# Turn between two sweeps re-packed: recurrence steps side by side, matmuls of the last Fourier stage apart from their evictions

### Which function is being tuned?

```python
xa, ga, u, v, f = mix_in(h, mod, norm_g[l, 1], w_in[l])          # 512 + 512 + 256 + 256 + 256 columns
y_lru = hf + hb                # bidirectional recurrence over conv(xa), h = a*h + b, both directions over all tokens
y_a = y_lru * gelu(ga)
y_b = gmlp_chunk(gelu(u), gelu(v), ws, bs)                        # 128-token chunks
y_c = fourier_mix(f)                                              # real part of a 2-D DFT over positions and channels
h = h + mod[..., 5, :] * (concatenate([y_a, y_b, y_c]) @ w_out)
h = ffn_sublayer(h, mod, 6, norm_g[l, 2], ffn_w_gu[l, 1], ffn_w_down[l, 1])
```

### Which lines change?

Four things move; the arithmetic is the same. (1) In a recurrence job, the product with the gate branch (`prod`) is a step of its own, emitted one job later. (2) The last block's `ga0` projection goes into the first run, the job steps are cut at other places, nearly all of them come before or within the first 62% of `fourier_a`, and the latent gMLP (`gl`) goes to 60 to 90% of it. `ft_last`, the load of the fourth Fourier operand, comes at 75% of the second run. (3) The previous block's gMLP results (`gp`) go through the `sg` buffers at every other step (`wide`), not through `yb` alone. (4) `fourier_b` returns its matmuls and its evictions as two lists, and for the last two k-blocks the evictions are emitted after the normalisation.

```diff
-        def gmlp_steps(sb, l, into=None):
+        def gmlp_steps(sb, l, into=None, wide=False):
...
-                        q = st["yb"]
-                        st["yb"] = 1 - q
-                        P.op("dve", lambda e: e.tensor_tensor(yb[q][:, 0:n], tm[:, 0:n], uS[:, j, off:off + n], ALU.mult),
-                             reads=[R_tm, R_u[j]], writes=[R_yb[q]])
-                        P.dma("sp", ybg[j, :, tok:tok + n], yb[q][:, 0:n], reads=[R_yb[q]],
-                              writes=[R_ybg[k] for k in blocks_of(tok, n)], key=f"ybs{q}", group=("yg", l))
+                        if wide:
+                            q = st["ost"]
+                            st["ost"] = (q + 1) % 3
+                            o, ro = ost[q], R_sg[q]
+                        else:
+                            q = st["yb"]
+                            st["yb"] = 1 - q
+                            o, ro = yb[q], R_yb[q]
+                        P.op("dve", lambda e: e.tensor_tensor(o[:, 0:n], tm[:, 0:n], uS[:, j, off:off + n], ALU.mult),
+                             reads=[R_tm, R_u[j]], writes=[ro])
+                        P.dma("sp", ybg[j, :, tok:tok + n], o[:, 0:n], reads=[ro],
+                              writes=[R_ybg[k] for k in blocks_of(tok, n)], key="ys" + ro.name, group=("yg", l))
...
+                if mode == "y":
+                    prod()
+
+            def prod():
+                Sl, R_l = bl[2]
                 nx, col = arg
                 P.op("pool", lambda e: e.tensor_tensor(NT[nx][:, cc, col:col + nl], Sl[:, 0:nl], ggaL[q][:, 0:nl], ALU.mult),
                      reads=R_l + rg, writes=[R_NT[nx][cc]])
 
             g = [lambda p=p, o=o, m=m: gates(p, o, m) for p in parts for (o, m) in split(p[2])]
-            return {"load": load, "load2": load2, "cast": cast, "gates": g, "decay": decay, "root": root, "fin": fin}
+            return {"load": load, "load2": load2, "cast": cast, "gates": g, "decay": decay, "root": root, "fin": fin, "prod": prod}
...
                     out += conv[k + 2]
                 if k + 1 < n:
                     out += jobs[k + 1]["gates"]
-                out += [jobs[k]["load2"], jobs[k]["root"], jobs[k]["fin"]]
+                out.append(jobs[k]["load2"])
+                if k:
+                    out.append(jobs[k - 1]["prod"])
+                out += [jobs[k]["root"], jobs[k]["fin"]]
                 if k + 1 < n:
                     out.append(jobs[k + 1]["decay"])
+                else:
+                    out.append(jobs[k]["prod"])
             return out
...
         def fourier_b(l, kb, ny, c0):
 
             desc0 = c0["ctx"]
-
-            def step(j):
+            box = {}
+
+            def mm(j):
                 if "t" not in dg_box:
                     dg_box["t"], ap_, dg_box["r"] = acquire(("dg", l))
                     dg_box["v"] = ap_[:, 0:1536].rearrange("p (a b) -> p a b", b=128)
                 dg, R_dg = dg_box["v"], dg_box["r"]
-                offc = c0["subs"][-1][0]
-                dst, R_dst = NT[ny][:, 6 + j, :], R_NT[ny][6 + j]
                 bank = nb()
+                box[j] = (bank, None)
...
                     return ins
                 rd = [x for r in range(4) for im in range(2) for x in eo_res((r * 2 + im) * 4 + j * 2 + kb % 2)]
                 P.op("pe", emit, reads=rd + [R_dg], writes=[R_ps[bank]])
-                tok = CTX + 512 * kb
-                n = 512
                 if kb == 3:
 
                     mid = na()
...
                     if j == 1:
                         ring.release(dg_box["t"])
                         dg_box.clear()
+                    box[j] = (bank, mid)
+
+            def post(j):
+                offc = c0["subs"][-1][0]
+                dst, R_dst = NT[ny][:, 6 + j, :], R_NT[ny][6 + j]
+                bank, mid = box[j]
+                tok = CTX + 512 * kb
+                n = 512
+                if kb == 3:
                     o, ro = (tm.bitcast(BF16), [R_tm]) if j == 0 else (ybb, R_yb)
                     P.op("act", lambda e: e.activation(o[:, 512:513], PS[mid][:, 0:1], AF.Copy), reads=[R_ps[mid]], writes=ro)
                     n = 513
...
                 tokm = CTX + L - (512 * kb + 511)
                 P.dma("sp", ybf[j, :, tokm:tokm + m], ost[q2][:, 0:m], reads=[R_sg[q2]],
                       writes=[R_ybf[k] for k in blocks_of(tokm, m)], key="fo" + R_sg[q2].name, group=("yf", l))
-            return [lambda j=j: step(j) for j in range(2)]
+            return [lambda j=j: mm(j) for j in range(2)], [lambda j=j: post(j) for j in range(2)]
...
             def ft_last():
                 ft[qorder[3]] = ft_load(qorder[3], n2, 3)
             gp = gmlp_steps(prev, l)
+            gp = [g for x in zip(gp[0::2], gmlp_steps(prev, l, wide=True)[1::2]) for g in x]
             gl = gmlp_steps(lsb, l, into=(ny, offC))
-            nls = 12
-            seq = rest5["f"] + rest["ga1"] + rest["v"]
-            run(seq, spread(lsteps[:2], 0.0, 0.1), spread(lsteps[2:5], 0.5, 1.0))
+            seq = rest5["f"] + rest["ga1"] + rest5["ga0"] + rest["v"]
+            run(seq, spread(lsteps[:2], 0.0, 0.02), spread(lsteps[2:6], 0.34, 0.6), spread(lsteps[6:10], 0.7, 1.0))
             ft_first()
-            run(rest5["ga0"] + rest5["ga1"] + [lambda: None] + rest5["u"] + rest5["v"],
-                spread(gp, 0.0, 0.55), spread(lsteps[5:nls], 0.0, 1.0))
-            ft_last()
+            run(rest5["ga1"] + rest5["u"] + rest5["v"],
+                spread(gp, 0.0, 0.24), spread(lsteps[10:19], 0.0, 1.0), [(0.75, ft_last)])
             load_y(c0sb, ny, True)
             load_h(c0sb, slot, "h")
-            lsteps = lsteps[nls:]
-            na_ = int(len(lsteps) * 0.75)
-            run(fourier_a(l, ft, qorder), spread(gl, 0.1, 0.4), spread(lsteps[:na_], 0.0, 1.0))
-            run(fourier_b(l, 0, ny, c0sb) + fourier_b(l, 1, ny, c0sb), spread(lsteps[na_:], 0.0, 0.8))
+            run(fourier_a(l, ft, qorder), spread(gl, 0.6, 0.9), spread(lsteps[19:], 0.0, 0.62))
+            for kb in (0, 1):
+                mm, post = fourier_b(l, kb, ny, c0sb)
+                for f in mm + post:
+                    f()
             if len(sbc) > 1:
                 jobs1 = second_jobs(l, dC, sbc[1], ny, na)
                 for f in lru_pre(jobs1):
                     f()
             run(wout_units(c0sb, slot, l, ny))
             nst = norm_steps(c0sb, slot, l, 2, nx, "mix")
-            fb2 = fourier_b(l, 2, ny, c0sb) + fourier_b(l, 3, ny, c0sb)
-            run(fb2, [(0.25, nst[0])], spread(nst[1:], 0.3, 1.0))
+            mm2, post2 = fourier_b(l, 2, ny, c0sb)
+            mm3, post3 = fourier_b(l, 3, ny, c0sb)
+            for f in [mm2[0], nst[0], mm2[1], mm3[0], mm3[1]] + nst[1:] + post2 + post3:
+                f()
             n1, n2 = nx, ny
```

### Where does the old version spend its time?

One profiled execution on the slowest core, in us unless ns is written; L12 is line 12 of the kernel. 1 busy time (PEld: TensorE's weight loads), 2 busy tenths in 40 slices (PEclk: granted clock), 3 DMA queues, 4 the chain that ended last, 5 costly groups with the idle time before them and its releaser, 6 DMA issues.

```text
span 5204.6 us, 85805 instructions; the slowest of 8 cores (5157.1 to 5204.6 us)
## 1 busy us (share of the span) xinstructions
PE 4827.4 (93%) x29137; PEld 2776.5 (53%) x29137; DVE 2107.6 (40%) x3165; ACT 1629.3 (31%) x2569; POOL 1149.6 (22%) x1083
## 2 busy tenths in 40 slices
PE   5988999999869899899999999999997789999998
PEld 3554555555435555555545655566644335555553
DVE  2226454545454423333222354434455453543422
ACT  2223332423444221222112243423334532332312
POOL 1313131312121212212111231312111231231210
PEclk9999999999989999999999999999998899999999
DMA  9974788877657867767467666766555544534534
GB/s 203 204 175 144 187 219 209 218 191 220 206 159 194 221 187 210 200 193 212 131 193 190 182 189 192 201 184 180 162 185 193 171 141 146 172 127 154 165 103 153
DMA packets 358024, 945.16 MB, mean 182 GB/s; under 512 B 38880, under 2 KB 117088, under 8 KB 350432
## 3 DMA queue, kind: packets, MB, share of 16 engines
q1 hardware_dynamic: 302880, 819.85, 49.4%
q0 software_dynamic: 54720, 119.82, 14.9%
HBM read 858.21 MB, written 201.12 MB: 204 GB/s over the span
## 4 chain that ended last, share of the span: by engine, by line
PE 69%; DMA 14%; DVE 7%; issue 4%; ACT 3%; POOL 1%; SPq 1%; DVEq 0%; ACTq 0%; POOLq 0%
PE ps L964 38%; PE ps L1014 18%; PE ps L1057 5%; DMA wgu_s<-arena 5%; PE ps L1612 4%; DMA arena<-wgu_h 2%; DMA wdn_s<-arena 2%; PE ps L1079 2%; DMA arena<-wgu_s 2%; DVE arena L1332 1%; DVE arena L1328 1%; SPq L117 1%; DVE arena L1336 1%; DVE arena L1201 1%; DMA arena<-fS 1%
## 5 line engine op out<-in xcount | busy, mean ns | idle before, releaser
L964 PE MATMUL ps<-arena 128*128 128x384 bf16 (+2 forms) x15136 | 2627.2, 335 | 107.1 <-DMA arena<-wgu_s 37.0
L964 PEld LDWEIGHTS ps<-arena 128*128 128x128 bf16 x15136 | 1483.7, 99 | 1203.1 <-issue 159.3
L1014 PE MATMUL ps<-arena 128*128 128x384 bf16 (+2 forms) x7568 | 1353.7, 341 | 28.4 <-ACT arena L1298 11.7
L975 DVE TENSOR_TENSOR arena<-arena,ps 128x384 bf16<-128x384 bf16 (+2 forms) x946 | 532.3, 569 | 1804.6 <-PE ps L964 1373.6
L1014 PEld LDWEIGHTS ps<-arena 128*128 128x128 bf16 x7568 | 755.0, 100 | 603.7 <-issue 64.0
L973 ACT ACTIVATE arena<-ps 128x384 bf16<-128x384 f32 (+2 forms) x946 | 468.5, 501 | 1507.4 <-PE ps L964 1405.1
L874 POOL TENSOR_TENSOR arena<-arena 128x768 f32<-128x768 f32 (+2 forms) x287 | 504.6, 1758 | 1194.0 <-ACT arena L872 1162.1
L872 ACT ACTIVATE arena<-arena 128x768 f32<-128x768 f32 (+1 forms) x287 | 228.3, 795 | 903.7 <-DVE arena L1021 517.6
L1021 DVE SCALAR_TENSOR_TENSOR arena<-ps,arena 128x384 f32<-128x384 f32 (+2 forms) x344 | 215.9, 630 | 608.7 <-PE ps L1014 519.2
L924 POOL TENSOR_SCALAR arena<-arena 128x768 bf16<-128x768 f32 (+2 forms) x252 | 267.4, 1061 | 575.7 <-DVE arena L917 549.0
L917 DVE TENSOR_TENSOR arena<-arena 128x768 f32<-128x768 f32 (+2 forms) x296 | 296.1, 1007 | 91.7 <-POOL arena L924 66.8
(11 more groups left out here) (116 smaller groups left out, 2476.8 us busy)
## 6 DMA issues: line engine op xcount, KB each, us to landing
arena<-wgu_s SPq DMA_DIRECT2D x506, 512.0 KB, 4.7
arena<-wdn_s SPq DMA_DIRECT2D x368, 352.0 KB, 3.6
arena<-wmod_h POOLq DMA_DIRECT2D x72, 512.0 KB, 9.4
hB<-arena SPq DMA_DIRECT2D x24, 1536.0 KB, 9.6
arena<-hB SPq DMA_DIRECT2D x24, 1536.0 KB, 10.4
arena<-win_s SPq DMA_DIRECT2D x66, 512.0 KB, 4.5
arena<-wgu_h POOLq DMA_DIRECT2D x132, 256.0 KB, 6.2
wgu_s<-arena SPq DMA_DIRECT2D x132, 256.0 KB, 5.3
```

The source lines that it names most:

```text
L964: ins = e.matmul(ps[:, 0:n], ap[:, kc * 256 + u * 128:kc * 256 + u * 128 + 128], NT[nx][:, kc, off:off + n], start=(kc == 0), stop=(kc == ...
L975: P.op("dve", lambda e: e.tensor_tensor(hid[:, j, off:off + n], sg[q][:, 0:n], PS[banks[1]][:, 0:n], ALU.mult), reads=[R_sg[q], R_ps[banks ...
L1014: ins = e.matmul(ps[:, 0:n], ap[:, jj * 128:jj * 128 + 128], hid[:, j, off:off + n], start=(j == 0), stop=(j == JC - 1))
```

### How long did it take before?

| what | value |
|---|---|
| median of 3 runs | 5196.2 us (5188.27, 5196.2, 5831.97) |
| the profiled execution: time / span of its slowest core | 5206.26 us / 5204.6 us |
| busy in that span: TensorE (PE) / VectorE (DVE) / ScalarE (ACT) / GpSimd (POOL) | 93% / 40% / 31% / 22% |
| granted TensorE clock, mean over the cores of each die | 0.964 / 0.972 |
| turn of layer 0, 1420 to 1480 us: PE / DVE / ACT busy, granted clock | 38.62 / 36.79 / 30.51 us of 60, 0.86 |
| turn of layer 0, 1480 to 1498 us: PE / DVE / ACT busy, granted clock | 6.80 / 13.31 / 9.37 us of 18, 0.76 |
| turn of layer 1, 4040 to 4080 us: PE / DVE / ACT busy, granted clock | 25.23 / 24.04 / 17.48 us of 40, 0.83 |

### Did it help?

Faster: a run takes 0.55% less time than it did.

The changed kernel takes 5165.77 us against 5196.2 us (medians); the ratio is 0.9945, 95% interval 0.9926 to 0.9965. Executions in which some cores showed a clearly lower granted clock are left out of all ratios and of the medians given with the experiments, and such cores out of the milestones. The profiled execution after has a span of 5164.2 us on its slowest core; the mean over its eight cores is 5148.4 us (5183.9 us before). TensorE is busy 93% of it, as before, and VectorE 41% (40%).

The account below looks back on a forecast made before the run. TensorE, fed in program order, sets the pace, with 86.9 us of waits on the path. Savings of 8, 13, 12 and 10 us sum to 43 us off 5196.2 us, so 5153 us, range 5122 to 5186.

Parts of the forecast that it names:

- four waits of TensorE in the turn: Second FFN's normalised input, gates' PSUM bank, last recurrence product, last Fourier operand; 86.9 us over both layers.
- Recurrence before the output projection: Output projection's wait for the last recurrence product: recurrence should finish before the Fourier stage's first half; 12 off 23.6 us.
- Fourier load and gates: Earlier last Fourier load: 8 off 11.9 us; gMLP steps behind all gate matmuls: net 13 off 26.9 us.
- End of the turn: Wait before the second FFN: last Fourier evictions after the normalisation let its chain run unbroken; 10 off 24.5 us.
- main risk: Gates packed into the first Fourier units stall TensorE on VectorE's scans, say 15 us more per layer; about 5225 us.

### Why was the prediction right, and where its terms were not?

The forecast was 5153 us with a range of 5122 to 5186 us and no change beyond 2%; the kernel took 5165.77 us. It took four waits of TensorE in the turn, in each of the two layers, and put a saving on each. The direction and the bound were right: all eight waits together were 86.9 us or 1.7%, and 2% stayed out of reach. The sum of 43 us off was too large, and its terms were sized wrongly in both directions; that the total still fell inside the range is partly luck, since one term that came to nearly nothing was made up in part by another that came to more than forecast.

Times within a turn are counted from the start of its first long run of projection matmuls, layer 0 and then layer 1, as means over the eight cores of one profile; the turn ends where the second FFN starts, and the tail is the stretch from there to the end of the span, in layer 1. Ratios are to the kernel before. The ratios of the variants overlap within their intervals, so it is these milestones that tell them apart.

**Main cause.** The main cause of the gain is that the first recurrence scan is emitted ahead of the first Fourier stage, which taking the product out of its step allows: these two edits give 20.3 of the 28.4 us by which the turns are shorter. In the kernel before, the first recurrence scan stood in VectorE's in-order queue behind a Fourier eviction, which waited for TensorE, which waited for the Fourier load. VectorE idled for 14.31 us (layer 0), with the scan's last input ready about 9 us before the scan began, and all that stood behind the scan ran late. One wait of TensorE came of it inside the first Fourier stage: the gates waited 10.9 and 11.1 us there, nearly all of it for a PSUM bank that a gMLP eviction on VectorE had to free. The rows of the kernel before show it (start us, us, instruction, idle before it and its releaser; L1167 is the gMLP, L1296 a gate, L1328 the start of the scan, L1310 the next job's decay, L1172 the eviction):

```profile
...
1436.98 0.41 PE L1167 MATMUL ps<-arena 128*64 128x128 bf16 x8
...
1447.21 0.37 PE L1296 MATMUL ps<-arena 128*128 128x257 bf16 x1 [7.87 <-DVE arena L1172]
...
```

```profile
...
1433.98 0.68 DVE L1328 TENSOR_TENSOR arena<-arena 128x513 f32<-128x513 f32 x1
...
1439.78 2.24 DVE L1310 SCALAR_TENSOR_TENSOR arena<-arena 128x513 f32<-128x513 f32 x2
...
1446.38 0.68 DVE L1172 TENSOR_TENSOR arena<-ps,arena 128x512 f32<-128x512 f32 x1
...
```

The change emits the scan before the first Fourier unit and takes the product, which overwrites the input of the last projection unit, out of the scan's step. With these two edits alone on the kernel before, the ratio was 0.9960 (0.9945 to 0.9976) and the turns were 10.0 and 10.3 us shorter; the whole change reaches 0.9945 (0.9926 to 0.9965) and 13.4 and 15.0 us. With the two edits alone the gates' waits in the Fourier stage fell to 1.4 us in each layer, and the output projection still waited 10.8 and 10.7 us for the last product (11.8 us before): both simply came some 10 us earlier. In the whole change, which emits the rest of the recurrence earlier too, the saving shows at the other place: the projection's wait fell to 1.5 us and under 0.4 us, and the gates still wait 11.3 us in each turn (14.7 and 15.0 us before), now for ScalarE. The earlier scan alone, with the product left inside its step, gave a ratio of 0.9991 (0.9966 to 1.0016) and turns 3.2 and 2.3 us shorter, because TensorE then waited 8.66 us for that product (layer 0, profiled core). No run takes the early scan out of the whole change, so that it is needed there is not shown.

**Recurrence before the output projection: forecast 12 us off 23.6 us, measured 20.2 us.** The stretch from the end of the first Fourier stage to the output projection fell from 20.7 us in both layers to 11.7 and 9.5 us. As forecast, the recurrence now ends before that stage does (106.2 and 106.0 us against 110.1 and 109.7 us). The forecast feared that VectorE would have too little room; it had room, since it had been standing still. The projection itself also became shorter, since no long idle stands before it; its 64 matmuls of layer 1 took 16.06 us after the 11.8 us wait and 13.98 us without it. In the rows of these two stretches (start:end, length, busy of PE, PEld, DVE, ACT and POOL, granted clock, DMA share, GB/s), first before, then after, the granted clock is 0.87 and 1.00, with 1.00 the 2.4 GHz level:

```profile
4065.60:4081.40 15.80, 15.80 (x64) 6.68 (x65) 5.26 (x7) 4.25 (x7) 7.99 (x7) 0.87 0.30 112
...
```

```profile
4021.70:4035.40 13.70, 13.70 (x65) 6.17 (x64) 5.58 (x9) 3.83 (x7) 5.41 (x5) 1.00 0.54 183
...
```

**Fourier load and gates: forecast 8 and 13 us off, measured 2.1 us for both together.** This is the step that failed. The forecast took the disappearance of a named wait for time won. The wait for the load did shrink (from 7.3 and 4.6 us to 0.4 and 1.1 us), but because TensorE arrives later: its first Fourier matmul starts at 64.5 us in both layers, where it started at 56.5 and 57.3 us. The load, placed two matmul units earlier in the program, in fact leaves later (its issue comes at 62.1 and 62.4 us, before at 57.1 and 57.9 us), and the first full Fourier run starts 66.8 and 67.2 us after the turn's start, before 63.3 and 63.1 us. The gates no longer wait for the gMLP's eviction, but, emitted earlier (the fourth job's by nine to ten Fourier units, not the eight of the forecast), for ScalarE: 11.8 and 11.1 us. The first Fourier stage ends at 110.1 and 109.7 us instead of 111.1 and 110.8 us, and that is all that two terms of 21 us came to. The forecast had named gates that stall on VectorE's scans as its main risk; they stall, but on ScalarE, behind the previous job's decay (a job is one of the recurrence's four channel groups). ScalarE's rows of the changed kernel (start us, us, instruction) show where a wait of TensorE of 5.54 us comes from, which ends at 1417.45 us:

```profile
...
1411.38 1.28 ACT L1311 ACT_TABLE_LOAD   x1
1412.68 1.52 ACT L1311 ACTIVATE arena<-arena 128x513 f32<-128x513 f32 x2
1414.11 1.13 ACT L1320 ACTIVATE arena<-arena 128x513 f32<-128x513 f32 x2
1415.26 1.28 ACT L1089 ACT_TABLE_LOAD   x1
1416.55 0.38 ACT L1089 ACTIVATE arena<-ps 128x256 bf16<-128x256 f32 x1
1416.83 0.47 ACT L1304 ACTIVATE arena<-ps,arena 128x257 f32<-128x257 f32 x1
...
```

From 1411.38 to 1416.55 us, 5.2 us, ScalarE swaps its table, does the decay (L1311, L1320), and swaps back; the tanh (L1304) that frees the gates' two PSUM banks stands behind it. Half of that is the two table loads of 1.28 us each. The Trainium skill ("ScalarE activation tables: per-element evaluation and per-set limits", section "What a function is on this engine") gives 1283 ns for one; the trace agrees. With the gates left in the Fourier stage, the product apart and the scan moved ahead, that stage ended at 102.8 and 101.5 us, some 8 us earlier than in the changed kernel, and all waits of the gates in the turn came to 3.5 and 3.0 us, against 11.3 us in each layer of the changed kernel. So packing the gates ahead seems to cost the Fourier stage what it gives the recurrence; the two kernels differ in the places of the gMLP and the load too, so this is argued from the waits and not shown alone. With the recurrence of the changed kernel spread over the whole first Fourier stage, not its first 62%, the turns were 3.7 and 0.6 us longer. Whether another order has both savings stays open; none was run.

**End of the turn: forecast 10 us off 24.5 us, measured 6.1 us, of which 4.1 us are given back.** From the output projection's start to the second FFN it took 49.1 and 35.1 us before, 45.7 and 32.4 us after; some 2 us of it in each layer is the projection itself at the higher clock (23.09 to 20.96 us in layer 0, 16.06 to 13.98 us in layer 1, on the profiled cores). The evictions now come in one burst through the three buffers that the FFN's SiLU writes next; in layer 1 the SiLU waits up to 11.4 us for their stores, and the tail grows from 1104.4 to 1108.5 us. With the old end put back the tail was 1102.3 us, the turns 11.6 and 12.3 us shorter than before the change, and the kernel's ratio 0.9963 (0.9947 to 0.9978): 26.0 us off in all, so the new end gains nothing. With buffers of their own the tail was 1103.7 us on cores 0 to 3 (1108.6 us on them in the changed kernel), and the SiLU no longer waited for a store. Tails of kernels with the old end lay between 1101.5 and 1104.7 us, so the wait is certain and its price only to some 3 us. With the new end alone on the kernel before, the SiLU's wait was 4.0 to 5.8 us and the tail 1102.5 us; so the burst needs something else of the change to cost this much, and what that is stays open. The forecast did not look behind the first FFN matmul.

Terms measured: 2.1 + 20.2 + 6.1 - 4.1 = 24.3 us, with 43 us forecast.

### What carries over to other kernels?

Look in the in-order queues for ready work behind a wait, and ask what keeps it from being emitted earlier: here it was one product that overwrote a live buffer, and taking it apart freed the whole chain. The wait to look for can be another engine's: the late scan held up a PSUM eviction behind it, and so TensorE. Size a reordering by milestones (when does this stage end?), not by waits that will vanish: a wait of 7.3 us went away here because its engine came later. When work is moved into a burst, check which buffers the stage behind it shares with it.

### What did the runs show that was not expected?

In layer 0 TensorE's wait ahead of the second FFN stayed at 13.3 us (14.4 us before), while in layer 1 it halved. In layer 0 of the profiled core the second FFN starts at 1526.06 us, 0.25 us after GpSimd's last normalisation step. The GpSimd rows of the changed kernel (start us, us, instruction, idle before it) show why its share of the normalisation starts late:

```profile
...
1513.27 1.68 POOL L117 DMA_DIRECT2D arena<-wmod_h  x3 [8.22 <-PE ps L1513]
1514.97 0.57 POOL L924 TENSOR_SCALAR arena<-arena 128x256 bf16<-128x256 f32 x1
...
1525.04 0.77 POOL L924 TENSOR_SCALAR arena<-arena 128x512 bf16<-128x512 f32 x1 [0.17 <-POOL arena L924]
...
```

The issue of a weight load into the table buffer of the last Fourier stage sits in GpSimd's queue ahead of its first normalisation step (L924), and waits until TensorE has done its last Fourier matmul (L1513). Since the change emits all of those matmuls first, the issue stands ahead of the whole of GpSimd's part. This is read from the trace alone; no run moved that load.

The first Fourier stage was expected to be held by its load, and the gates by the place of the gMLP. The kernel with only the product apart and the scan ahead still waits 7.5 us for that load (layer 0, core 0), and ends the stage 8 to 9 us earlier than the kernel before. The first scan and the next decay are done while VectorE would stand still, and the gMLP's eviction, which had started 8.5 to 9.8 us after its matmul behind them, starts 0.9 to 2.0 us after it.
